# Six weight chunks of the last block's projections multiplied as seven quarter products (Strassen)

## The diff under test

The weights of a chunk are cut into four blocks of 512 x 256, the tokens into four of 128 x 512. Seven products of a token block (or sum of blocks) and a weight block (or sum) replace the eight of before, in Winograd's form of Strassen's scheme. VectorE makes four token sums once and four weight sums per chunk, two of them in place in the ring. Four of the seven products are added up one after another in one PSUM bank, and ScalarE copies the bank to the destination after each of the first three, so that the corners of the result get different partial sums; VectorE adds the rest to three corners, and ScalarE applies Silu or Sigmoid in place. `weight_sum`, `token_sums` and the results lie in SBUF that is free at the time.

```diff
             names = "abc"[:len(shape)]
             return ap.rearrange(f"p ({' '.join(names)}) -> p {' '.join(names)}", **dict(zip(names, shape)))
 
+        token_sums = mkv[:].rearrange("p l k n -> p (l k n)").rearrange("p (s c t) -> p s c t", s=4, c=4)
+        weight_sum = [[W(at, 4, 256) for at in (RET["sd"], RET["tmp"], RET["sd"], RET["tmp"], W_AB, RET["tmp"])], prm[:, 0, 1, :].rearrange("p (c n) -> p c n", c=4)]
+
+        def tokens_of(i, j):
+
+            return xT[:, 4 * j:4 * j + 4, i * P:(i + 1) * P]
+
+        def block_of(n, j, l):
+
+            return ring[:, n % RING, :].rearrange("p (c n) -> p c n", c=8)[:, 4 * j:4 * j + 4, 256 * l:256 * (l + 1)]
+
...
+
+        def seven_to(m):
+
+            at, half = (RET["v"], RET["rg"], RET["gate"])[m // 2], m % 2
...
+            opened = []
+
+            def partial(b, at, tokens, weights, first=False):
+
+                for c in range(4):
+                    ins = pe.matmul(b[:, at:at + 256], lhsT=tokens[:, c, :], rhs=weights[:, c, :], start=first and c == 0, stop=(c == 3), skip_group_check=True)
+                return ins
+
+            def open_seven(m, n):
+
+                chunk(n)
+                b = bank("a", by=(S("last_part"), m + 1))
+                opened.append(b)
+                full("a", partial(b, 0, tokens_of(0, 0), block_of(n, 0, 0), True))
+
+            def seven(m, n, between):
+
+
+                chain = opened[m]
+                full("v", partial(bank("v", by=(S("corner"), 3 * m + 1)), 0, tokens_of(0, 1), block_of(n, 1, 0), True))
+                pe.wait_ge(S("kept"), 3 * m + 1)
+                pe.wait_ge(S("weight_sums"), 4 * m + 3)
+                partial(chain, 0, token_sums[:, 1], weight_sum[1]).then_inc(S("part"), 1)
+                corner = bank("a", by=(S("corner"), 3 * m + 3))
+                cornered.append(taken["a"])
+                full("a", partial(corner, 0, token_sums[:, 2], block_of(n, 0, 1), True))
+                pe.wait_ge(S("kept"), 3 * m + 2)
+                partial(chain, 0, token_sums[:, 0], weight_sum[0][m]).then_inc(S("part"), 1)
+                between()
+                pe.wait_ge(S("kept"), 3 * m + 3)
+                partial(chain, 0, token_sums[:, 3], block_of(n, 1, 1)).then_inc(S("part"), 1)
+                pe.wait_ge(S("corner"), 3 * m + 2)
+                pe.wait_ge(S("weight_sums"), 4 * m + 4)
+                partial(corner, 0, tokens_of(1, 1), block_of(n, 1, 0)).then_inc(S("part"), 1)
+                return S("part"), 4 * m + 4
...
 
             freed[n] = nat(as_cols(n), xT, DC, 512, "v", "rope"); n += 1
             wait_made("joined")
-            for half in range(2):
-                freed[n] = nat(as_cols(n), xT, DC, 512, "a", "rv"); n += 1
-            freed[n] = nat(as_cols(n), xT, DC, 512, "a", "rg"); n += 1
-            tile(as_cols(n), xT, DC, 512, 0, "a", "rg")
-            wait_made("rope")
-            turn(W(RET["q"], TC, 512), 4, "rqk", rings="a")
-            turn(W(RET["k"], TC, 512), 4, "rqk", rings="a")
-            freed[n] = tile(as_cols(n), xT, DC, 512, 1, "a", "rg"); n += 1
+
+            def heads_turned():
+                wait_made("rope")
+                turn(W(RET["q"], TC, 512), 4, "rqk", rings="v")
+                turn(W(RET["k"], TC, 512), 4, "rqk", rings="a")
+
+            sevens.extend(range(n, n + 6))
+            open_seven(0, n)
+            pe.wait_ge(S("token_sums"), 4)
+            freed[n] = seven(0, n, lambda: open_seven(1, n + 1)); n += 1
+            freed[n] = seven(1, n, lambda: open_seven(2, n + 1)); n += 1
+            freed[n] = seven(2, n, lambda: open_seven(3, n + 1)); n += 1
+            freed[n] = seven(3, n, heads_turned); n += 1
             wait_made("rqk")
-            wait_made("rv")
+            pe.wait_ge(S("corner"), 3 * 2)
+            pe.wait_ge(S("last_part"), 2)
...
                             ins = pe.matmul(b[:, i * RET_V:(i + 1) * RET_V], lhsT=sd[:, g % 2, j, i * P:(i + 1) * P],
                                             rhs=v[:, j, g * RET_V:(g + 1) * RET_V], start=(j == 0), stop=(j == TC - 1))
                     full("a", ins)
-            freed[n] = nat(as_cols(n), xT, DC, 512, "a", "gate"); n += 1
             yT, comb = W(RET["yT"], DC, T), W(W_COMB, TC, D)
-            w = as_cols(n)
-            tile(w, xT, DC, 512, 0, "a", "gate")
-            freed[n] = tile_around(w, xT, 1, "a", "gate", lambda: turn(W(RET["y"], TC, D), DC, "oT", "gn", rings="v")); n += 1
+            open_seven(4, n)
+            freed[n] = seven(4, n, lambda: open_seven(5, n + 1)); n += 1
+            freed[n] = seven(5, n, lambda: turn(W(RET["y"], TC, D), DC, "oT", "gn", rings="v")); n += 1
             wait_made("oT")
-            wait_made("gate")
             freed[n] = nat(as_cols(n), yT, DC, 512, "v", "joined"); n += 1
             w = as_cols(n)
             tile(w, yT, DC, 512, 0, "v", "joined")
...
                 for first in range(0, blocks, 4):
                     m = min(4, blocks - first)
                     empty(pT[:, first:first + m, :].rearrange("p b k -> p (b k)"), "att_pT", n=m * P)
+
+            chains = []
+
+            def keep_first_part(m):
+
+                b = bank()
+                chains.append(b)
+                took[0] += 1
+                act.copy(seven_to(m)[0], b[:, 0:256]).then_inc(S("kept"), 1)
+
+            def keep_part(m, k):
+
+                act.wait_ge(S("part"), 4 * m + k)
+                act.copy(seven_to(m)[k + 1], chains[m][:, 0:256]).then_inc(S("kept"), 1)
+
+            def last_part(m, func=ACT.Copy):
+
+                act.wait_ge(S("part"), 4 * m + 3)
+                act.activation(seven_to(m)[1], chains[m][:, 0:256], func).then_inc(S("last_part"), 1)
+
+            def in_place(m, func, product):
+
+                for k, at in enumerate((0, 3, 2)):
+                    act.wait_ge(S("corner"), 3 * m + k + 1)
+                    act.activation(seven_to(m)[at], seven_to(m)[at], func).then_inc(S(product + "_a"), 1)
 
             def routed(k):
 
@@ -1542,24 +1626,40 @@
...
             act.activation(lg[:, 0, :], dec[:], ACT.Abs).then_inc(S("dec_abs"), 1)
             act.wait_ge(S("dec_abs"), 1)
             act.activation(lg[:, 1, :], lg[:, 0, :], ACT.Exp, scale=-1.0).then_inc(S("dec_exp"), 1)
+            keep_first_part(0)
+            for m in range(2):
+                keep_part(m, 1)
+                keep_part(m, 2)
+                keep_first_part(m + 1)
+                last_part(m)
             Dm = W(RET["D"], RET_HEADS, TC * T)
             act.wait_ge(S("ret_e"), RET_HEADS)
             for h in range(RET_HEADS):
                 act.activation(Dm[:, h, :], Dm[:, h, :], ACT.Exp).then_inc(S("ret_d"), 1)
-            v, rg, y = W(RET["v"], TC, D), W(RET["rg"], TC, D), W(RET["y"], TC, D)
-            for half in range(2):
-                nat(v[:, :, half * 512:(half + 1) * 512], 512, "rv")
-            nat(rg[:, :, 0:512], 512, "rg", ACT.Silu)
-            empty(rg[:, 0, 512:D], "rg", ACT.Silu)
-            for name in ("qT", "kT"):
-                for t in range(TC):
-                    empty(W(RET[name], 4, T)[:, :, t * P:(t + 1) * P], "rqk")
-            empty(rg[:, 1, 512:D], "rg", ACT.Silu)
+            y = W(RET["y"], TC, D)
+            keep_part(2, 1)
+            keep_part(2, 2)
+            keep_first_part(3)
+            last_part(2, ACT.Silu)
+            in_place(2, ACT.Silu, "rg")
+            keep_part(3, 1)
+            keep_part(3, 2)
+            for t in range(TC):
+                empty(W(RET["kT"], 4, T)[:, :, t * P:(t + 1) * P], "rqk")
+            last_part(3, ACT.Silu)
+            in_place(3, ACT.Silu, "rg")
             for h in range(RET_HEADS):
                 empty(y[:, :, h * RET_V:(h + 1) * RET_V], "ret_y")
-            gate = W(RET["gate"], TC, D)
-            for half in range(2):
-                nat(gate[:, :, half * 512:(half + 1) * 512], 512, "gate", ACT.Sigmoid)
+            keep_first_part(4)
+            keep_part(4, 1)
+            keep_part(4, 2)
+            keep_first_part(5)
+            last_part(4, ACT.Sigmoid)
+            in_place(4, ACT.Sigmoid, "gate")
+            keep_part(5, 1)
+            keep_part(5, 2)
+            last_part(5, ACT.Sigmoid)
+            in_place(5, ACT.Sigmoid, "gate")
             for t in range(TC):
                 for j in range(0, DC, 4):
                     empty(xT[:, j:j + 4, t * P:(t + 1) * P], "xT")
...
             output(oT[:, 3, :], True)
             rotate("q", 1)
             join(NA["gate"])
+
+            def sum_tokens():
+
+                s = token_sums
+                dve.tensor_tensor(s[:, 0], tokens_of(1, 0), tokens_of(1, 1), ALU.add).then_inc(S("token_sums"), 1)
+                dve.tensor_tensor(s[:, 2], tokens_of(0, 0), tokens_of(1, 0), ALU.subtract).then_inc(S("token_sums"), 1)
+                dve.wait_ge(S("token_sums"), 1)
+                dve.tensor_tensor(s[:, 1], s[:, 0], tokens_of(0, 0), ALU.subtract).then_inc(S("token_sums"), 1)
```

(76 more changed lines are left out.)

## The program it belongs to

```python
IN_SPLITS = (RET_QK_WIDTH, RET_QK_WIDTH, RET_V_WIDTH, RET_V_WIDTH, NA_WIDTH, NA_WIDTH, NA_WIDTH, XA_WIDTH, N_BRANCHES * D_MODEL)
...
def _retention_branch(rq, rk, rv, rg, dec_f, dec_b, gn_gain, w_o):
    ...
    q = _rope(rq.reshape(b, s, RET_HEADS, RET_QK_DIM).astype(jnp.float32)) * (RET_QK_DIM ** -0.5)
    k = _rope(rk.reshape(b, s, RET_HEADS, RET_QK_DIM).astype(jnp.float32))
    v = rv.reshape(b, s, RET_HEADS, RET_V_DIM).astype(jnp.float32)
    ...
    y = y_fwd + y_bwd
    mu = jnp.mean(y, axis=-1, keepdims=True)
    var = jnp.mean(jnp.square(y - mu), axis=-1, keepdims=True)
    y = (y - mu) * lax.rsqrt(var + GN_EPS)
    y = y.transpose(0, 2, 1, 3).reshape(b, s, RET_V_WIDTH) * gn_gain.astype(jnp.float32)
    return (jax.nn.silu(rg) * y.astype(rg.dtype)) @ w_o
...
        h = _rmsnorm(x, g_mix[l])
        rq, rk, rv, rg, nq, nk, nv, xq, gate_logits = jnp.split(h @ w_in[l], split_points, axis=-1)
        y_ret = _retention_branch(rq, rk, rv, rg, ret_decay_fwd[l], ret_decay_bwd[l], ret_norm_gain[l], w_ret_o[l])
        ...
        g_ret, g_na, g_xa = jnp.split(jax.nn.sigmoid(gate_logits), N_BRANCHES, axis=-1)
        x = x + (g_ret * y_ret + g_na * y_na + g_xa * y_xa) @ w_out[l]
```

## The kernel as it stood

| what | value |
|---|---|
| time, median of three runs | 1760.3 us |
| span of the profiled execution | 1758.2 us |
| PE busy | 1691.3 us (96%), 8222 matmul records |
| PEld busy | 853.8 us (49%) |
| DVE busy | 324.8 us (18%), 772 instructions |
| ACT busy | 284.8 us (16%), 535 instructions |
| DMA, mean over the span | 340 GB/s |
| PE's share of the chain that ended last | 65% |
| DMA's share of the chain that ended last | 15% |
| where the change acts | about 1363 to 1455 us of the span |

### Its profile

The page is one execution under the profiler, slowest core; times in us unless marked ns, Lnnn a source line. Parts: engine busy times, 40 slices in busy tenths (PEclk is TensorE's granted clock), DMA queues, the critical chain, the costliest instruction groups (busy, mean ns, idle before and its releaser), DMA issues.

```text
span 1758.2 us, 18849 instructions
## 1 busy us (share of the span) xinstructions
PE 1691.3 (96%) x8222; PEld 853.8 (49%) x8222; DVE 324.8 (18%) x772; ACT 284.8 (16%) x535; POOL 60.0 (3%) x90
## 2 busy tenths in 40 slices
PE   8999999989998999999998998999999999999997
PEld 7764443333333776543443333356644454565653
DVE  1340000000000325200000000031222231322222
ACT  2301110101010232100110001114140110222212
POOL 4000000000000101000000000022000000000000
PEclk9999999999999999999999999999999999999999
DMA  9878999999999935899999999997244434489996
GB/s 328 303 286 347 427 428 427 428 428 427 425 428 422 381 148 213 348 427 427 428 427 428 429 425 428 427 336 270 97 142 144 152 135 186 196 350 426 423 425 266
DMA packets 84802, 597.32 MB, mean 340 GB/s; under 512 B 5768, under 2 KB 14720, under 8 KB 51424
## 3 DMA queue, kind: packets, MB, share of 16 engines
q1 hardware_dynamic: 81152, 586.28, 82.1%
q0 software_dynamic: 3552, 9.65, 1.7%
HBM read 594.86 MB, written 1.05 MB: 339 GB/s over the span
## 4 chain that ended last, share of the span: by engine, by line
PE 65%; issue 18%; DMA 15%; DVE 1%; ACT 0%; POOL 0%; SPq 0%; POOLq 0%; DVEq 0%
PE psum L727 28%; PE psum L508 15%; DMA ring<-in_w_gate_dram 10%; PE psum L549 8%; DMA ring<-in_w_up_dram 4%; PE psum L712 3%; PE psum L762 2%; PE psum L556 2%; PE psum L576 1%; PE psum L673 1%; PE psum L589 1%; PE psum L604 1%; PE psum L783 1%; PE psum L500 1%; DMA ring<-in_w_mem_k_dram 0%
## 5 line engine op out<-in xcount | busy, mean ns | idle before, releaser
L727 PE MATMUL psum<-ring,xT 128*64 128x512 f32 (+1 forms) x2048 | 423.3, 560 | 36.8 <-DMA ring<-in_w_up_dram 17.0
L727 PEld LDWEIGHTS psum<-ring,xT 128*64 128x64 f32 x2048 | 146.3, 137 | 284.8 <-issue 248.2
L508 PE MATMUL psum<-ring,xT 128*128 128x512 f32 x576 | 251.8, 593 | 0.0
L727 PE MATMUL psum<-ring,work 128*64 128x512 f32 x1056 | 234.6, 593 | 1.5 <-ACT work L1381 1.4
L508 PEld LDWEIGHTS psum<-ring,xT 128*128 128x128 f32 x576 | 108.1, 190 | 129.8 <-issue 129.7
L1939 DVE TENSOR_TENSOR work<-work,psum 128x512 f32<-128x512 f32 (+1 forms) x48 | 43.4, 904 | 634.2 <-PE psum L727 629.0
L727 PEld LDWEIGHTS psum<-ring,work 128*64 128x64 f32 x1056 | 75.1, 137 | 145.8 <-issue 138.5
L549 PE MATMUL psum<-xT,ring 128*128 128x256 f32 x512 | 113.3, 380 | 0.7 <-DVE xT L1622 0.7
L1381 ACT COPY work<-psum 128x512 f32<-128x512 f32 (+1 forms) x48 | 24.7, 514 | 523.3 <-PE psum L783 523.3
L549 PEld LDWEIGHTS psum<-xT,ring 128*128 128x128 f32 x512 | 96.2, 190 | 14.5 <-DVE xT L1622 1.3
L1278 ACT ACTIVATE work<-psum 128x512 f32<-128x512 f32 (+1 forms) x86 | 49.0, 589 | 226.2 <-PE psum L508 107.7
(11 more groups left out here) (281 smaller groups left out, 1280.6 us busy)
## 6 DMA issues: line engine op xcount, KB each, us to landing
ring<-in_w_up_dram SPq DMA_DIRECT2D x53, 2048.0 KB, 23.9
ring<-in_w_down_dram SPq DMA_DIRECT2D x52, 2048.0 KB, 23.3
ring<-in_w_gate_dram SPq DMA_DIRECT2D x51, 2048.0 KB, 22.7
ring<-in_w_in_dram SPq DMA_DIRECT2D x16, 2048.0 KB, 10.3
ring<-in_w_exp_up_dram SPq DMA_DIRECT2D x16, 2048.0 KB, 19.1
ring<-in_w_exp_down_dram SPq DMA_DIRECT2D x10, 2048.0 KB, 20.8
work<-in_w_gate_dram SPq DMA_DIRECT2D x9, 2048.0 KB, 15.2
work<-in_w_exp_gate_dram SPq DMA_DIRECT2D x9, 2048.0 KB, 15.8
```

Source lines behind the costliest of these rows:

```text
L508: ins = pe.matmul(b[:, cols_at[0]:cols_at[1]], lhsT=lhsT(c), rhs=rhs(c), start=(c == order[0]), stop=(c == order[-1]))
L727: ins = pe.matmul(to[part * CAP:(part + 1) * CAP, 0:n], lhsT=lhsT, rhs=w[:, half * n:(half + 1) * n], start=first, stop=last)
```

## On the chip

The edit saved 0.63% of the run time.

The changed kernel takes 1748.82 us (median, 1747.79 to 1749.75) where the kernel before took 1759.88 us in the same comparison. The ratio is 0.9937, 95% interval 0.9925 to 0.9949.

What follows compares the result with a forecast made beforehand. TensorE was taken to bound the kernel where the change acts. A saving between 5.1 and 9.5 us, less about 1 us at the first chunk and the retention's entry, gave 1754.0 us, range 1749.5 to 1760.5 us.

Steps and rivals of the forecast that it cites:

- the edges of short products: Six chunks, 42 products of eight records: at 0.234 us a record they cost 78.8 us, leaving 5.1 us saved.
- TensorE bounds the stretch: From 1350 to 1400 us TensorE is busy 50.00 of 50 us at full granted clock; VectorE works 13.07 us.
- The price of a record: TensorE's six chunks: 0.437 us for 512 columns, 0.221 to 0.234 us for 256; saving 9.5 or 5.1 us.
- The 1 us expected to be lost at the first chunk and at the entry to the retention: At the first chunk and the entry to the retention, about 1 us of the saving is lost.
- VectorE would not pace TensorE: First four chunks: VectorE's sums, corner additions and old work take about 41 us, under the 50 us TensorE needs.
- The strongest way to a slower kernel: VectorE's queue late with weight sums or corner addition before the seventh product: 12 us lost, about 1763 us; slower 0.12.
- the waits for ScalarE's copies lie behind another product: In the chunks, each wait for a ScalarE copy lies behind another product of 1.8 us; no steady stall.
- the saving would reach the end: Last stage, DMA share 1.01 and 425 GB/s: loads start when the ring is freed, moving forward with TensorE.

## Looking back

### Why the prediction was wrong: the edges of short products were priced at up to 4.4 us and cost nothing

**The main cause of the measured outcome.** TensorE bounds the stretch where the six chunks are multiplied, and one product in eight is left out there. With an eighth product put back into each of the six chunks, and all sums, copies and waits kept, the kernel took 1759.58 us against 1748.82 us with seven and 1759.88 us before the change. The stretch from the first value chunk to the retention's output projection takes 97.4 us before, 86.65 us after, and 97.0 us with the eighth product (read, as all distances here, from the starts of TensorE's groups).

**That TensorE bounds the stretch was right.** It was busy for 50.00 of 50 us between 1350 and 1400 us before the change and is so after it, at the full granted clock both times.

**The price of a record was the step that failed.** A record is one matmul line of the trace, and each f32 matmul leaves two. The prediction divided busy sums by counts. From 0.221 us for a record of 256 columns it had a saving of 9.5 us at best, from 0.234 us for one in short groups 5.1 us, and it took in effect the middle, 7.3 us, less 1 us for losses at the edges of the stretch: 6.3 us. The 7.3 us are the term that was mis-sized. By starts, a record of 512 columns takes 0.4292 us and one of 256 takes 0.2159 us, and the six chunks went from 82.4 to 72.5 us, 9.8 us less. The edges of the short groups cost nothing; the 0.234 us was a matter of reading. A group of eight shows 1.89 us of busy time because its last 0.16 us (the drain) lie over the next group's start, which comes after 1.73 us. The 0.234 us were moreover a mean over groups of 8, 8 and 16 records. The trace of the kernel before held the right price already: a group of eight at 1423.75 us, the next at 1425.48 us, 0.216 us a record. (One of eight at 1419.17 us is followed only after 1.89 us; there the next group's weight loads stood idle for 0.40 us, waiting for VectorE, and such a wait hides in the drain.) With the six chunks' matmuls cut in two and no product left out, where the price of 0.221 to 0.234 us asked for 2.5 to 7.5 us more, the kernel took 1759.26 and 1759.71 us (the two halves of a bank filled in alternation, and one after the other) and the stretch grew by 0.5 us.

The Trainium skill, in the page "TensorE: Matmul & The Clock Gate" (section "Wait — 56ns, not 53.3ns?"), puts the distance of back-to-back matmuls at their columns over 2.4 GHz plus 2.5 ns. If each record here counts twice its columns, which is assumed and not shown by a run, an estimate by that rule is 429.2 and 215.8 ns. The trace agrees with 429.2 and 215.9 ns, and so does the 0.5 us that 192 more records cost (192 x 2.5 ns). The same skill's page "Perfetto Trace Analysis" (section "Identifying the Most-Contended Engine") calls matmul busy time no good measure of how close a kernel is to roofline, because pipelined matmuls look smaller in the trace. As a price of one matmul it misled here too, but the other way: busy time over count made the records of short groups 8 per cent too dear (0.234 against 0.2159 us).

**The 1 us expected to be lost at the first chunk and at the entry to the retention was not lost.** The list of TensorE's waits is empty between 1361 and 1449 us of the changed kernel, the first seven products take 1373.90 - 1361.81 = 12.09 us, like those that follow, and the last product of the fourth chunk (1410.18 us) is followed by the retention after 1.73 us.

**A gain was overlooked.** The diff also leaves out TensorE's wait for all gate tiles ahead of the retention's output projection. In the kernel before TensorE stood idle there for 0.73 us, for ScalarE's last Sigmoid of 0.60 us. With this one wait taken out of the kernel before, the idle was gone and the projection started 0.9 us earlier, though the time (1758.53 us, ratio 0.9996, interval 0.9986 to 1.0006) can't show so little. It explains why the stretch shrank by 10.8 us and not by 9.8 us. So of the difference to the 6.3 us forecast, 2.5 us are the price of the records, 1 us the loss that did not come, and 0.9 us this wait. The time lies 0.7 us below the range given (from 1749.5 us), so without any one of the three it would have fallen inside.

**That VectorE would not pace TensorE was right.** Its load was foreseen at 6.1 us a chunk and about 41 us in the first four chunks (the terms add up to 40.3 us), under TensorE's 50 us. It measured 34.2 us in the 48.4 us of these chunks, and a part of the rest runs ahead of them (the weight sums of the first chunk end at 1355.76 us). The timeline of VectorE in the second chunk shows it waiting, not waited for:

```profile
1377.55 0.42 DVE L2282 TENSOR_TENSOR work<-psum,work 128x256 f32<-128x256 f32 x1 [1.16 <-PE psum L583]
1377.89 1.22 DVE L2284 TENSOR_TENSOR ring<-ring,prm 128x1024 f32<-128x1024 f32 x1
1379.03 1.22 DVE L2271 TENSOR_TENSOR work<-ring 128x1024 f32<-128x1024 f32 x1
1380.16 1.22 DVE L2272 TENSOR_TENSOR ring<-ring 128x1024 f32<-128x1024 f32 x1
1381.30 1.22 DVE L2276 TENSOR_TENSOR prm<-ring,work 128x1024 f32<-128x1024 f32 x1
1383.21 0.42 DVE L2294 TENSOR_TENSOR work<-psum,work 128x256 f32<-128x256 f32 x1 [0.69 <-ACT work L1398]
```

The corner addition that TensorE needs before the last product of the chunk ends at 1383.63 us, and that product starts at 1385.99 us, 2.4 us later, and it is the same 2.4 us in all six chunks. The strongest way to a slower kernel had been said to be a VectorE that comes late, "at 2 us a chunk"; 2 us later than it came, it would still have been in time, and the prediction did not say how near this lay. When two of the four sums were made twice, 2.3 us more a chunk and 14.0 us in all, the time was 1749.12 us and the stretch 0.7 us longer: that dose uses up the margin. In the third and the fifth chunk, where the decay matrix and the statistics of the heads stand ahead in VectorE's queue, the corner addition then ended at 1398.36 and 1435.20 us, and the product that waits for it started at 1398.42 and 1435.25 us, 0.2 us late each.

**That the waits for ScalarE's copies lie behind another product was right, and this margin is the narrower one.** TensorE adds the next product into a bank only after ScalarE has copied the partial sum out:

```profile
1382.73 0.37 ACT L1398 COPY work<-psum 128x256 f32<-128x256 f32 x1 [3.08 <-PE psum L583]
```

This copy ends at 1383.10 us, and the product that waits for it starts at 1384.26 us, 1.2 us later. No run made ScalarE slower, so what happens when this is used up is not shown.

**That the saving would reach the end was right.** The first matmuls behind the block's output projection started at 1516.67 us before and at 1505.14 us after, 11.5 us earlier, and the profiled spans are 1758.2 and 1746.1 us, 12.1 us apart, though the expert weights of the last stage run at 424 GB/s with a DMA share of 1.01. The loads of these weights begin when ring chunks are set free, and TensorE sets these free earlier: while the block's output projection runs, one is issued at 1488.52 us before and at 1476.99 us after, 11.5 us earlier, and one in the expert stage at 1540.57 and 1528.39 us. Of the 12.1 us, 0.7 us lie ahead of the first value chunk (1362.49 against 1361.81 us), where the kernels are alike, and about 0.6 us behind the output projections, also in alike code. Both are taken as the scatter of single executions: in the profiles of the six variants the first value chunk begins between 1361.65 and 1363.13 us, though TensorE's code ahead of it is the same. The medians differ by 11.1 us. With two of the six chunks multiplied as before, and the wait for the gate back, the kernel took 1752.75 us, 3.9 us more, where two chunks' saving and the wait make 4.2 us by the starts.

### What to carry to other kernels

Price a matmul by the distance between starts of neighbouring groups, never by busy time over count: here the last 0.16 us of each group overlapped the next, and they weigh most on the short groups whose price is in question. Where TensorE is full and the other engines have room, one level of Strassen's scheme in f32 can give nearly its whole eighth (13.73 to 12.09 us a chunk here, 12 per cent). In this kernel each wait between products is covered by another product and the sums are made a chunk ahead, with 2.4 us to spare for VectorE and 1.2 us for ScalarE in a chunk of 12.1; without this order it was not tried. Read the diff for waits that it drops beside its main matter, and look in the trace for the idle that each of them makes.

### What the runs showed of the hardware beyond what was expected

A record of 256 f32 columns costs half of one of 512 to within 1.3 ns of 215.9, with a weight load of 190 ns of its own for each; TensorE's weight loads rose from 22.21 to 38.76 us of 50 us without slowing it. VectorE's sums of 1.22 us read and write one slot of the ring (1379.03 to 1381.38 us in the changed kernel) while TensorE streams another slot of it (from 1379.08 to 1380.81 us), and neither got slower: a sum took 1.22 us there and 1.216 us on data in `work` and `prm` before the change, and TensorE's record took 0.2159 us beside the sums and 0.2158 us in the kernel before with narrow halves, where there are none. An idle that the profile puts down to "issue" can be a real wait for another engine: here it was the wait for ScalarE's last gate tile, and taking that wait away made it vanish.
